# One direction to a slot in a two-way gated delta scan, with the fp32 state update placed behind the merges

## What was changed

Each step now holds one direction and one chunk. Steps are numbered S = 0 to 207 over four heads, 52 a head, and step S runs in slot 3 * (S // 2) + 10 + S % 2, so two of every three slots hold a step, both of the same group. `yb` and the PSUM regions hold one direction. VectorE does `Sb` ahead of the merges k = 3 to 8 of the slot as before, and `Sf` behind them.

```diff
-    t = -1
-    for h in range(4):
-        for i, st in enumerate(steps):
-            t = max([t + 1] + [every * (NG * h + a["n"]) + 10 for a in st])
-            at[t] = (h, i)
+    for S in range(4 * NS):
+        at[every * (S // 2) + 10 + S % 2] = S
...
-        yb = [SB(esD, "yb%d" % i, [128, 2, 128], BF16) for i in range(2)]
+        yb = [SB(esD, "yb%d" % i, [128, 128], BF16)[:] for i in range(2)]
...
-            act.copy(fl(yb[S % 2][:])[:, lo:256], banks[4][:, lo:256]).then_inc(*yb_ok.up(S))
+            act.copy(yb[S % 2], banks[4][:, 0:128]).then_inc(*yb_ok.up(S))
...
+        def pe_kv(pe, S):
+            h, a = step(S)
+            N = NG * h + a["n"]
             pe.wait_ge(*yb_ok.at(S))
+            if a["last"]:
                 return
             if S:
+                pe.wait_ge(*Sf_ok.at(state_of(S - 1)))
+                if step(S - 1)[1]["own"]:
                     pe.wait_ge(*o_dve.at(S - 1))
+            pe.wait_ge(*kpp_ok.at(N))
+            pe.matmul(banks[5][:, 0:128], kpp[N % 6][:, a["j"], :], yb[S % 2]).then_inc(*kvp.up(S))
+
+        def pe_o(pe, S):
+            h, a = step(S)
+            if a["own"]:
+                N = NG * h + a["n"]
+                pe.wait_ge(*qk_ok.at(N))
+                pe.wait_ge(*Sf_ok.at(state_of(S)))
+                if step(S - 1)[1]["own"]:
+                    pe.wait_ge(*o_dve.at(S - 1))
+                pe.matmul(banks[5][:, 128:256], qkr[:, N % 6, a["j"], :], yb[S % 2]).then_inc(*op.up(S))
...
-                if sl["y"] and sl["y"][1] < NST - 1:
-                    dve_state(dve, *sl["y"], Sb, Sb_ok)
-                    dve_state(dve, *sl["y"], Sf, Sf_ok)
+                if sl["y"] is not None and not step(sl["y"])[1]["last"]:
+                    dve_state(dve, sl["y"], Sb, Sb_ok)
                 for N, h, g, k in sl["live"]:
                     if 3 <= k <= 8:
                         dve_merge(dve, N, g, k - 1)
+                if sl["y"] is not None and not step(sl["y"])[1]["last"]:
+                    dve_state(dve, sl["y"], Sf, Sf_ok)
```

More of the change, by code:

```diff
@@ L128, in gdn_groups @@
             order.append((0, a))
-    groups = []
-    where = {}
+    groups, steps = [], []
     for n, (d, a) in enumerate(order):
@@ L133, in gdn_groups @@
         groups.append(dict(n=n, d=d, c0=min(cc), full=OWN0 <= min(cc) < OWN1))
[L134 to L144, removed]
+        for x, c in enumerate(cc):
+            t = 2 * a + x
+            steps.append(dict(d=d, c=c, n=n, j=c - min(cc), t=t, own=OWN0 <= c < OWN1, last=t == len(chunks[d]) - 1))
     return groups, steps
@@ L152, in gdn_plan @@
     at = {}
-    t = -1
-    for h in range(4):
-        for i, st in enumerate(steps):
-            t = max([t + 1] + [every * (NG * h + a["n"]) + 10 for a in st])
-            at[t] = (h, i)
+    for S in range(4 * NS):
+        at[every * (S // 2) + 10 + S % 2] = S
     span = every * NG
     plan = []
-    for slot in range(t + 3):
+    for slot in range(max(at) + 3):
         live = []
@@ L260, in build @@
         Sb = [SB(esD, "Sb%d" % i, [128, 2, 128], BF16) for i in range(2)]; Sf = [SB(esD, "Sf%d" % i, [128, 2, 128], F32) for i in range(2)]
-        yb = [SB(esD, "yb%d" % i, [128, 2, 128], BF16) for i in range(2)]; otmp = [SB(esD, "otmp%d" % i, [128, 128], F32) for i in range(2)]
+        yb = [SB(esD, "yb%d" % i, [128, 128], BF16)[:] for i in range(2)]; otmp = [SB(esD, "otmp%d" % i, [128, 128], F32) for i in range(2)]
         Mn = SB(esD, "Mn", [128, 4, 2, 128], BF16); Xs = SB(esD, "Xs", [128, 4, 2, 128], BF16)
@@ L361, in build, with step, state_of @@
         NG, NST = len(groups), len(steps)
-        used = {NG * h + a["n"]: NST * h + i for h in range(4) for i, st in enumerate(steps) for a in st}
+        def step(S):
+            return S // NST, steps[S % NST]
+        def state_of(S):
+            return S - 1 if S >= 0 and step(S)[1]["last"] else S
         pb = [("k", b, t, n) for b, (t, n) in enumerate([(0, CTX)] + [(t, 512) for t in range(CTX, T, 512)])]
@@ L375, in build @@
         TY = {12: 0, 13: 1, 15: 2, 18: 3}
+        before = {S: max(x for x in range(S) if steps[x % NST]["d"] == steps[S % NST]["d"]) for S in range(4 * NST) if steps[S % NST]["t"]}
+        forward = {(S // NST, steps[S % NST]["c"]): S for S in range(4 * NST) if steps[S % NST]["d"] == 0}
         def is_conv(x):
@@ L695, in pe_gdn @@
             for sl in plan:
[L696 to L699, removed]
+                if sl["y"] is not None:
+                    pe_y(pe, sl["y"])
+                if sl["o"] is not None:
+                    pe_o(pe, sl["o"])
                 for N, h, g, k in sl["live"]:
@@ L702, in pe_gdn @@
                 pe_between(pe, sl["h"], sl["rel"], 0)
-                if sl["y"]:
-                    pe_kv(pe, *sl["y"])
+                if sl["y"] is not None:
+                    pe_kv(pe, sl["y"])
                 for N, h, g, k in sl["live"]:
@@ L767, in pe_second, with pe_y @@
             m.then_inc(*edp.up((N, l)))
-        def pe_y(pe, h, i):
-            S = NST * h + i
+        def pe_y(pe, S):
+            h, a = step(S)
+            N = NG * h + a["n"]
             if S:
                 pe.wait_ge(*yb_ok.at(S - 1))
-                if [a for a in steps[(S - 1) % NST] if a["own"]]:
+                if step(S - 1)[1]["own"]:
                     pe.wait_ge(*o_act.at(S - 1))
[L776 to L786, removed]
+            pe.wait_ge(*wt_ok.at(N))
+            old = Sb[(a["t"] - 1) % 2][:, a["d"], :]
+            m = pe.matmul(banks[4][:, 0:128], ED[N % 6][:, a["j"] * 128:(a["j"] + 1) * 128], vtok[h % 2][:, a["c"], :], True, a["t"] == 0)
+            if a["t"]:
+                pe.wait_ge(*Sb_ok.at(before[S]))
+                m = pe.matmul(banks[4][:, 0:128], WT[N % 6][:, a["j"], :], old, False, True)
+            if a["own"]:
+                m = pe.matmul(banks[4][:, 128:256], qT[h % 2][:, a["c"] - OWN0, :], old)
@@ L787, in pe_y @@
             m.then_inc(*yp.up(S))
-        def pe_kv(pe, h, i):
-            S = NST * h + i
+        def pe_kv(pe, S):
+            h, a = step(S)
+            N = NG * h + a["n"]
             pe.wait_ge(*yb_ok.at(S))
-            if i == NST - 1:
+            if a["last"]:
                 return
             if S:
-                pe.wait_ge(*Sf_ok.at(S - 1 if i else S - 2))
-                if [a for a in steps[(S - 1) % NST] if a["own"]]:
+                pe.wait_ge(*Sf_ok.at(state_of(S - 1)))
+                if step(S - 1)[1]["own"]:
@@ L1192, in act_z, with act_tail_sq @@
             act.activation(th[0], (banks[7] if h < 3 else banks[6])[:, :], AF.Tanh, scale=0.5).then_inc(*zth.up((h, g)))
[L1194 to L1205, removed]
+        def act_tail_sq(act, S):
+            h, a = step(S)
+            if a["own"] and a["d"]:
+                oc = a["c"] - OWN0
+                act.wait_ge(*o_pool.at(S))
+                if oc + 2 < NOWN:
+                    act.wait_ge(*t_sq.at(h, oc + 2))
+                elif h:
+                    act.wait_ge(*t_sq.at(h - 1, oc % 2))
+                    act.wait_ge(*t_dve.at(h - 1, "ms"))
+                act.activation(junk[:, oc % 2, :], oacc[:, oc, :], AF.Square, accum_out=oss[:, 0, oc:oc + 1]).then_inc(*t_sq.up((h, oc)))
         def act_tail_ln(act, h):
@@ L1268, in act_gdn @@
             for sl in plan:
-                if sl["y"]:
-                    act_y(act, *sl["y"])
+                if sl["y"] is not None:
+                    act_y(act, sl["y"])
                 for N, h, g, k in sl["live"]:
                     act_first(act, N, k)
[L1273 to L1276, removed]
+                if sl["y"] is not None:
+                    act_o(act, sl["y"])
+                if sl["sq"] is not None:
+                    act_tail_sq(act, sl["sq"])
                 act_between(act, sl["h"], sl["rel"])
@@ L1294, in act_first, with act_y, act_o @@
                 act.copy(fl(WT[r]), bk[:, 0:256]).then_inc(*wt_ok.up(N))
-        def act_y(act, h, i):
-            S = NST * h + i
+        def act_y(act, S):
             act.wait_ge(*yp.at(S))
-            lo = 0 if len(steps[i]) == 2 else 128
-            act.copy(fl(yb[S % 2][:])[:, lo:256], banks[4][:, lo:256]).then_inc(*yb_ok.up(S))
[L1302 to L1318, removed]
+            act.copy(yb[S % 2], banks[4][:, 0:128]).then_inc(*yb_ok.up(S))
+        def act_o(act, S):
+            h, a = step(S)
+            if a["own"]:
+                oc = a["c"] - OWN0
+                act.wait_ge(*yp.at(S))
+                if a["d"] == 0:
+                    if h:
+                        act.wait_ge(*t_y.at(h - 1, oc // 4))
+                    to = oacc[:, oc, :]
+                else:
+                    two = [x for x in range(S) if step(x)[1]["own"] and step(x)[1]["d"]][-2:]
+                    if len(two) == 2:
+                        act.wait_ge(*o_pool.at(two[0]))
+                    to = otmp[S % 2][:]
```

(55 more changed lines are left out.)

## The program it belongs to

```python
def step(S, xs):
    u_c, w_c, q_c, qk_c, k_c, gl = xs
    v_new = u_c - jnp.einsum('bhck,bhkv->bhcv', w_c, S)
    o = jnp.einsum('bhck,bhkv->bhcv', q_c, S) + jnp.einsum('bhij,bhjv->bhiv', qk_c, v_new)
    S = gl * S + jnp.einsum('bhck,bhcv->bhkv', k_c, v_new)
    return S, o

o_f = gated_delta_rule(q, k, v, g_f, jax.nn.sigmoid(b_f))
o_b = to_bwd(gated_delta_rule(to_bwd(q), to_bwd(k), to_bwd(v), to_bwd(g_b), to_bwd(jax.nn.sigmoid(b_b))))
```

## The kernel as it stood

| What | Value |
|---|---|
| time, median of 3 | 2101.83 us (2100.78 to 2102.14) |
| profiled execution | 2100.19 us, span 2098.6 us on its slowest core |
| TensorE matmul busy | 1712.9 us (82%) |
| VectorE busy | 1012.3 us (48%) |
| ScalarE busy | 877.3 us (42%) |
| GpSimd busy | 560.2 us (27%) |
| scan, first to last state update | 262.8 to 1179.8 us |

### One profiled run, no edit

The page is one execution under the profiler, slowest core; times in us unless marked ns, Lnnn a source line. Parts: engine busy times, 40 slices in busy tenths (PEclk is TensorE's granted clock), DMA queues, the critical chain, the costliest instruction groups (busy, mean ns, idle before and its releaser), DMA issues.

```text
span 2098.6 us, 44141 instructions; the slowest of 8 cores (2076.3 to 2098.6 us)
## 1 busy us (share of the span) xinstructions
PE 1712.9 (82%) x14043; PEld 1070.6 (51%) x14174; DVE 1012.3 (48%) x2653; ACT 877.3 (42%) x2265; POOL 560.2 (27%) x766
## 2 busy tenths in 40 slices
PE   6449888887888888888888397597449899999998
PEld 2435456555555556555566286486314444444443
DVE  0532455666566555665556346746644423223212
ACT  2834345555455544554434514615523324233211
POOL 0012233132322422232112256566501102112010
PEclk9559999979999889988999599799769999999999
DMA  8631001000010000002232221100099969879490
GB/s 269 239 43 11 6 2 15 4 7 2 7 12 2 7 2 2 7 15 69 96 100 70 28 38 22 21 2 1 16 235 172 200 136 119 131 117 127 83 141 40
DMA packets 156684, 137.21 MB, mean 65 GB/s; under 512 B 22320, under 2 KB 139824, under 8 KB 156464
## 3 DMA queue, kind: packets, MB, share of 16 engines
q0 software_dynamic: 118816, 55.68, 22.1%
q1 hardware_dynamic: 37648, 78.70, 11.4%
HBM read 181.65 MB, written 8.39 MB: 91 GB/s over the span
## 4 chain that ended last, share of the span: by engine, by line
PE 62%; DVE 11%; issue 9%; DMA 7%; ACT 6%; POOL 2%; SPq 1%; DVEq 1%; ACTq 0%; POOLq 0%
PE bank L78 60%; DMA wst<-w_fi 3%; DMA xt<-xs 2%; PE bank L81 2%; DVE yT L109 2%; ACT Xs L87 2%; DVE Sf L103 2%; SPq L115 1%; ACT L84 1%; DVE Sb L103 1%; POOL ksq L93 1%; ACT yT L87 1%; DVE rts L93 1%; DMA aT<-w_out 1%; DVE rst L106 1%
## 5 line engine op out<-in xcount | busy, mean ns | idle before, releaser
L109 DVE CAST_PREDICATED yT<-lm,bank 128x256 bf16<-128x256 uint8 (+1 forms) x728 | 270.8, 407 | 287.7 <-PE bank L78 208.1
L78 PE MATMUL bank<-yT,wst 128*128 128x512 bf16 x1380 | 311.7, 384 | 13.4 <-DMA wst<-w_fi 9.6
L87 ACT CAST Xs<-bank 128x256 bf16<-128x256 f32 x624 | 210.9, 379 | 112.3 <-PE bank L78 110.5
L78 PEld LDWEIGHTS bank<-yT,wst 128*128 128x128 bf16 x1408 | 138.2, 99 | 180.4 <-issue 21.7
L115 POOL DMA_DIRECT2D wst<-w_fi x88 | 78.0, 893 | 442.1 <-PE bank L78 436.1
L87 ACT CAST yT<-bank 128x256 bf16<-128x256 f32 (+2 forms) x188 | 87.3, 464 | 230.4 <-PE bank L78 228.8
L78 PE MATMUL bank<-hT,wqk 128*128 128x512 bf16 (+2 forms) x719 | 178.8, 378 | 3.0 <-ACT Lrow L87 1.5
L93 POOL TENSOR_TENSOR Ks<-ktg,neG 128x256 bf16<-128x256 bf16 x104 | 63.7, 612 | 414.7 <-DVE ktg L90 403.1
L93 DVE TENSOR_TENSOR aT<-bank,sg 128x512 bf16<-128x512 f32 x88 | 60.8, 691 | 225.2 <-PE bank L78 184.1
L78 PE MATMUL bank<-yT,Mn 128*128 128x128 bf16 x1248 | 152.6, 230 | 19.1 <-DVE yT L109 6.8
L78 PE MATMUL bank<-wfo,aT 128*128 128x512 bf16 x690 | 151.9, 379 | 0.7
(11 more groups left out here) (243 smaller groups left out, 3392.6 us busy)
## 6 DMA issues: line engine op xcount, KB each, us to landing
wst<-w_fi POOLq DMA_DIRECT2D x88, 512.0 KB, 9.3
xt<-xs SPq DMA_DIRECT2D x34, 512.0 KB, 5.6
ob<-w_fo SPq DMA_DIRECT2D x22, 512.0 KB, 8.1
kT<-ada_w SPq DMA_DIRECT2D x8, 1024.0 KB, 5.2
vtok<-ada_w SPq DMA_DIRECT2D x8, 1024.0 KB, 5.3
x<-xo SPq DMA_DIRECT2D x16, 512.0 KB, 9.7
out<-ob SPq DMA_DIRECT2D x16, 512.0 KB, 2.9
adw<-ada_w SPq DMA_DIRECT2D x2, 2048.0 KB, 13.7
```

The lines of the kernel that those rows point to most:

```text
L78: return self.real.matmul(out, lhsT, rhs, start=start, stop=stop) if self.real else Nothing()
L87: return self.real.copy(out, in_) if self.real else Nothing()
L109: return self.real.copy_predicated(out, mask, data) if self.real else Nothing()
```

## A guess before measuring

The prediction took TensorE to bound the gated delta scan, with short waits, Sf's the largest. A 20 us gain from spreading less 8 us of added Sf waits gave net 12 us faster: 2090 us, range 2065 to 2118.

## Measured

Run time went up by 1.6%.

The changed kernel took 2137.45 us, median of 3 runs (2135.68 to 2138.28), against 2101.83 us before: ratio 1.0164, 95% interval 1.0146 to 1.0182. It is 35.6 us slower. The profiled execution spans 2134.1 us on its slowest core.

The account below looks back on a forecast made before the run.

Parts of the forecast that it names:

- the size of that wait: Gated delta scan: output product waits for late Sf, about 0.3 us in perhaps a fifth of 128 steps, 8 us lost.
- The strongest way to the other side: Scan: Sf wait bites in most of 128 steps, 38 us against 20 us gained, about 2120 us; slower had 0.26.
- The gain of 20 us from the spreading: Scan's 72 shared slots: fewer updates ahead of the merges save 0.45 us each, 32 us at most; 20 us taken.
- the excess of a slot with two steps over an empty one: Scan: slot with both directions 3.72 us, slot without a step 2.67 us; one shared slot cost 1.05 us.
- priced a slot with one step: Scan: one-step slot put at 2.67 + 0.3 = 2.97 us, so two steps cost 0.6 us over two empty slots.
- the arithmetic stays the same: Scan: the change removes no arithmetic; TensorE's own share of the excess, some 0.3 us, only moves.
- the 72 further ScalarE copies: Scan: ScalarE gets 72 more small copies, claimed to lie off the path; no time was given for them.

## Afterwards

### Why the prediction was wrong

The forecast was 2090 us, 12 us faster; the kernel is 35.6 us slower, at 2137.45 us, and outside the range of 2065 to 2118 us.

**The main cause.** The fp32 state update Sf was put behind the merges, but TensorE's output product (`pe_o`), the second thing in the next slot's order, waits for Sf: it writes the PSUM bank that Sf is computed from. Every merge product queues behind it. TensorE's wait for Sf rose from 36.7 to 69.9 us. With Sf put back ahead of the merges, and still one direction to a slot, the kernel took 2102.2 us (ratio to before 1.0006); with Sf moved alone in the kernel before, 2151.1 us; with everything of the change kept and only the output product moved behind the merge products, 2084.3 us.

**The step that failed** is the size of that wait. The prediction named it, and gave it 0.3 us in a fifth of 128 steps, 8 us, on the ground that it bites only where VectorE is late. With one direction to a slot, Sf behind the merges instead of ahead cost 35 us (2102.2 to 2137.45 us), over four times the 8 us. That is 0.28 us for each of the 128 steps: a price of 0.3 us comes close, but over all of the steps and not over a fifth. The output product waits for Sf in 96 of the 128 steps. The trace of before already said that a fifth was too few: its 52 waits for Sf all stand before the output product, so VectorE was late in 52 of 128 steps while Sf was still ahead of the merges. In the last five groups of each head (four of the last head), where both kernels have one step in a slot and only the place of Sf differs, it cost 14.7 us in 38 steps, 0.39 us each; with Sf moved alone in the kernel before, that stretch took 172.0 us against 158.8, and with one direction to a slot and Sf ahead 159.0 us.

Why it bites so often is argued from the traces. In the kernel before VectorE waited 208.1 us, in 127 pieces, for the products that the merges need; an update ahead of the merges runs partly in such time, so it costs less than its length. Behind the merges it comes after the last thing that the next slot's merge products need, and the output product makes them wait for it too. In one slot of the first head the merge products started 1.53 us after Sb in place of 1.07 us: 0.46 us lost, more than the 0.34 us of the update.

**The strongest way to the other side**, that the wait bites in most of the 128 steps, was this mechanism. Its 38 us are close to the 35 us measured; the gain of 20 us set against it did not come, so its 2120 us is still 17 us short. Its chance was set too low: slower had 0.26.

**The gain of 20 us from the spreading** came out as nothing by itself: one direction to a slot, with Sf ahead, 2102.2 against 2102.8 us, and groups 4 to 21 of the heads, where before both directions share a slot, 627.7 against 624.7 us. The prediction took the excess of a slot with two steps over an empty one, 1.05 us, from one pair of slots of the last head and priced a slot with one step from it; the runs do not bear that price out. With Sf ahead the spreading did cut TensorE's waits for Sf and Sb from 45.9 to 32.0 us and the one for ScalarE's Xs from 16.1 to 8.4 us, but its waits for the merges, for GpSimd's Ks and for ScalarE's yb grew by 11.6 us together, and in groups 4 to 21 of the second and third head the granted clock was 0.91 and 0.92 in place of 0.96 and 0.94. No run isolates which of these took the gain back. With Sf behind the merges the spreading does help: 2137.45 against 2151.1 us, and 632.9 against 652.2 us in that stretch; this fits one exposed update (0.34 us) in place of two (0.60 us). So the parts do not add: 0 and +48 us alone, +35.6 us together.

**What was right:** the arithmetic stays the same, with 14043 matmul records of TensorE in both traces. That the 72 further ScalarE copies cost nothing is not shown: with Sf ahead the spreading came out at zero, a gain and a cost that no run separates, and TensorE's wait for ScalarE's yb rose from 2.7 to 4.6 us.

**The clock** follows the waits in these runs. From the first to the last group's `ktg` copy (a VectorE copy, one for each group), 27 us longer than before, TensorE's busy time rose from 780.1 to 788.5 us at the same work, with the granted clock of the second head's first four groups at 0.74 in place of 0.85 of full speed (full is 2.4 GHz, the lower level 1.2 GHz). TensorE had stood still more in the stretch before it (the last five groups of the first head, 46.5 us long in place of 43.0, with 35.1 us busy in both). Part of the 27 us may be this. The spreading by itself does not lower the mean clock: with it kept, that of the slowest core is 0.893 in the changed kernel, 0.901 with Sf put back ahead and 0.903 with the output product moved (0.901 before).

### What to carry to other kernels

An operation taken off one engine's critical stretch must also leave the wait list of whatever stands early in the other engine's order. Before moving an operation back, list all who wait for it, those that only share a memory bank too, and look at what stands behind each of them in its queue. Price a wait by whether its producer will be the last thing its engine does in the slot, not only by how often it was waited for before; and look at which instruction those waits stand before. Test two such moves together as well as alone: here Sf late cost 48 us and the output product late 22 us, each alone in the kernel before, and with one direction to a slot the two together gained 18.5 us over the kernel before.

### What the runs showed of the hardware that was not expected

Nothing new of the chip itself. What was not expected is how little the busy times say of it: the changed kernel and the same kernel with the output product behind the merge products differ in nothing but one place in TensorE's order. VectorE's busy time differs by 1.7 us (1015.9 and 1014.2 us), TensorE's by 11.5 us (1720.2 and 1708.7 us), and the time by 53 us (2137.45 and 2084.3 us).
